# Making a weight piece's low part one piece earlier and moving eight gathered rows to a later stage

### Which function is being tuned?

```python
def reference(x, ...):
    ...
    y = jnp.concatenate([rms_norm(y_sb, out_norm_sb[layer]), rms_norm(y_sg, out_norm_sg[layer])], axis=-1)
    x = x + y @ w_out[layer]
    h2 = rms_norm(x, norm_ffn[layer])
    x = x + peer_ffn(h2, peer_w_query[layer], peer_sub_keys[layer], peer_u[layer], peer_v[layer])

def peer_ffn(h, w_query, sub_keys, expert_u, expert_v):
    ...
    q = rms_norm((hf @ w_query).reshape(t, PEER_HEADS, 2 * PEER_KEY_DIM))
    ...                                   # 16 experts of 16384 for each of 8 heads and each token
        u_sel = jnp.take(expert_u, idx, axis=0)
        act = jax.nn.gelu(jnp.einsum('tkd,td->tk', u_sel, hb).astype(jnp.float32), approximate=False) * gb
        v_sel = jnp.take(expert_v, idx, axis=0)
        return jnp.einsum('tk,tkd->td', act.astype(hb.dtype), v_sel)
```

### What was edited?

Two things change. First, three rows fewer are done beside the output pieces (26 for 29) and five fewer beside the query pieces (30 for 35); the eight go to the spread over the pieces from BOTH to LAST (158 for 150). Second, VectorE's low part of piece n+2, not only that of n+1, now stands ahead of the rows of piece n: in the output pieces behind the additions, in the query pieces behind the squares. The number of low parts and of rows stays the same.

```diff
@@ fill_rows
     for n in range(OUT_B, AHEAD - 1):
-        ROWS_AT[n] = 0 if n == QUERY_B - 1 else 1 if n == QUERY_B - 2 else 3 if n >= QUERY_B and n % 3 == 2 else 2
+        ROWS_AT[n] = 0 if n == QUERY_B - 1 else 1 if n == QUERY_B - 2 or n % 4 == 3 and n < QUERY_B else 2
@@ VectorE, output pieces
                     wait_piece(dve, n - 1)
                     for t in range(TB):
                         add_x1((n - OUT_B) // 4 - 1, t)
+                lo_upto(min(n + 2, QUERY_B))
                 rows_step(ROWS_AT[n])
@@ VectorE, query pieces
             for n in range(QUERY_B, AHEAD):
                 if n > QUERY_B and n % 4 == 0:
                     add_squares((n - QUERY_B) // 4 - 1)
-                lo_upto(min(n + 1, AHEAD - 1))
+                lo_upto(min(n + 2, AHEAD - 1))
```

### What does the profiler show before the change?

How to read it: one execution, slowest core, us unless ns; L and a number is a source line. 1 busy time by engine, 2 the same in 40 slices (tenths; PEclk the granted TensorE clock), 3 DMA queues, 4 the chain that set the end, 5 groups by cost and what they waited for, 6 DMA issues and landing times.

```text
span 2907.4 us, 43259 instructions
## 1 busy us (share of the span) xinstructions
PE 2776.5 (95%) x17757; PEld 2620.2 (90%) x17757; DVE 2156.7 (74%) x2888; ACT 1257.6 (43%) x1692; POOL 1517.5 (52%) x661
## 2 busy tenths in 40 slices
PE   8899999978998999999999899999999999999998
PEld 6687788866888999999999899999999999999998
DVE  7856646776787789989995677776677777777786
ACT  7656532447323333347774333333333333333331
POOL 0100253322342368862223787887867766777873
PEclk9999999989999999999999999999999999999999
DMA  9747638863897979998999899999999999999996
GB/s 373 279 161 274 231 137 350 342 226 136 336 380 294 352 278 351 341 347 338 374 359 378 323 369 372 345 375 366 363 369 359 370 371 344 363 380 365 389 358 243
DMA packets 188846, 949.47 MB, mean 327 GB/s; under 512 B 17712, under 2 KB 77152, under 8 KB 78912
## 3 DMA queue, kind: packets, MB, share of 16 engines
q1 hardware_dynamic: 116064, 485.54, 44.4%
q0 software_dynamic: 60848, 440.59, 39.3%
q10 hardware_dynamic: 11808, 21.70, 2.1%
HBM read 906.46 MB, written 41.22 MB: 326 GB/s over the span
## 4 chain that ended last, share of the span: by engine, by line
PE 73%; DMA 10%; DVE 7%; ACT 5%; POOL 2%; issue 2%; SPq 1%; DVEq 0%; ACTq 0%
PE ps L1795 14%; PE ps L2095 8%; PE ps L2094 8%; PE ps L2093 8%; PE ps L2162 8%; PE ps L2164 8%; PE ps L2163 8%; PE ps L1782 4%; DVE ring_lo L1177 3%; DMA rows<-peer_u_rows,idx_far 2%; PE ps L2136 2%; ACT ring_hi L734 2%; DMA g_in<-gelu_scratch 2%; POOL ring_lo L653 2%; DMA ring_raw<-peer_u 2%
## 5 line engine op out<-in xcount | busy, mean ns | idle before, releaser
L653 POOL TENSOR_TENSOR ring_lo<-ring_raw,ring_hi 128x2048 fp32r<-128x2048 f32 x207 | 972.1, 4696 | 542.6 <-ACT ring_hi L734 540.4
L734 ACT ACTIVATE ring_hi<-ring_raw 128x2048 fp32r<-128x2048 f32 x396 | 754.6, 1917 | 656.0 <-DMA ring_raw<-peer_u 229.0
L2162 PE MATMUL ps<-a_hi,ring_hi 128*128 128x304 f32 x2048 | 628.5, 307 | 37.0 <-POOL ring_lo L653 11.1
L2093 PE MATMUL ps<-bT_hi,ring_hi 128*128 128x304 f32 x2048 | 619.7, 303 | 3.7 <-POOL ring_lo L653 2.2
L2164 PE MATMUL ps<-a_hi,ring_lo 128*128 128x304 f32 x2048 | 623.1, 304 | 0.0
L2163 PE MATMUL ps<-a_lo,ring_hi 128*128 128x304 f32 x2048 | 620.3, 303 | 0.0
L2095 PE MATMUL ps<-bT_hi,ring_lo 128*128 128x304 f32 x2048 | 617.2, 301 | 0.0
L2094 PE MATMUL ps<-bT_lo,ring_hi 128*128 128x304 f32 x2048 | 615.7, 301 | 0.0
L1177 DVE TENSOR_TENSOR ring_lo<-ring_raw,ring_hi 128x2048 fp32r<-128x2048 f32 x193 | 465.0, 2427 | 114.0 <-ACT ring_hi L734 114.0
L2162 PEld LDWEIGHTS ps<-a_hi,ring_hi 128*128 128x128 f32 x2048 | 389.5, 190 | 43.4 <-issue 21.1
L688 POOL DMA_INDIRECT rows<-peer_u_rows,idx_far x128 | 211.8, 1655 | 412.2 <-DVE z_far L1425 360.7
(11 more groups left out here) (328 smaller groups left out, 3769.9 us busy)
## 6 DMA issues: line engine op xcount, KB each, us to landing
ring_raw<-peer_u SPq DMA_DIRECT2D x128, 1024.0 KB
ring_raw<-peer_v SPq DMA_DIRECT2D x128, 1024.0 KB
ring_raw<-w_in SPq DMA_DIRECT2D x80, 1024.0 KB
ring_raw<-w_out SPq DMA_DIRECT2D x32, 1024.0 KB
ring_raw<-w_query SPq DMA_DIRECT2D x32, 1024.0 KB
g_quad<-gates_scratch SPq DMA_DIRECT2D x32, 640.0 KB
gelu_scratch<-ahead ACTq DMA_DIRECT2D x72, 152.0 KB
g_in<-gelu_scratch SPq DMA_DIRECT2D x72, 152.0 KB
```

What stands on the lines that cost most here:

```text
L653: pool.tensor_tensor(ring_lo[s][:], ring_raw[s][:], ring_hi[s][:].bitcast(F32), ALU.subtract)\
L734: act.activation(ring_hi[place(n)][:], ring_raw[place(n)][:], ACT.Copy).then_inc(hi_ok[SLOT[n]], 1)
L2093: pe.matmul(dst, hi[:, e], bT_hi[:, k, 0:NEAR], start=(k == 0), stop=False)
L2162: pe.matmul(dst, hi[:, col], a_hi[:, par, e, :], start=(e == 0), stop=False)
```

### How long did it take before?

| | before |
|---|---|
| median of 3 runs | 2909.12 us (2902.98 to 2919.87) |
| profiled execution, its own time | 2909.12 us |
| span of the profile | 2907.4 us |
| TensorE matmul busy | 2776.5 us (95%) |
| VectorE busy | 2156.7 us (74%) |
| ScalarE busy | 1257.6 us (43%) |
| GpSimd busy | 1517.5 us (52%) |
| HBM traffic over the span | 326 GB/s |

### What did the forecast say?

The prediction took TensorE's waits for VectorE to cost time at 775 to 1055 us, and the late stage to have holes for part of the moved transfer. Sum: 2909 - 12 + 4 = 2901 us, range 2887 to 2917 us.

### Did it help?

Run time went up by 0.68%.

| | before | after |
|---|---|---|
| median of 22 runs each | 2900.93 us (2884.28 to 2919.87) | 2921.44 us (2905.26 to 2934.57) |
| ratio, 95% interval | | 1.0068 [1.0051, 1.0085] |
| span of the profile | 2907.4 us | 2935.4 us |

A forecast was written before the change was run, and what follows sets the result against it.

The forecast's parts named there:

- 4 us for eight rows more in the late stage: Last shared stage, 2100 to 2875 us: eight added rows, spread over 112 pieces, cost 4 us for later low parts and clock.
- the 22 us of transfer: Last shared stage: the eight rows bring 8.4 MB, 22 us at 381 GB/s, part of which fits into holes.
- the 345 GB/s of the stretch from 2340 to 2420 us: In the last shared stage: rate 345 GB/s with TensorE idle 5.5 us, so part of the transfer fits into holes.
- the prediction's strongest rival: Late stage already bound by transfers: pays 22 us, wins back only 6 us early, giving 2925 us; slower had chance 0.13.
- 12 us for the query and output pieces: Early stretch, 775 to 1055 us: about 12 us taken back from waits, clock, squares and time before the query pieces.
- TensorE's wait of 7.2 us for a low part: Early stretch, 775 to 1055 us: TensorE's longest wait for VectorE's low parts, 7.2 us, is taken back.
- the slow piece after it (10.07 us): Early stretch: the piece after the long wait takes 10.07 us against 8.44; 1.6 us of clock is taken back.
- The 2 us hoped for from TensorE's wait for VectorE's sums of squares: Early stretch, 775 to 1055 us: about 2 of the 5.7 us TensorE waits for the squares is taken back.
- The milder rival: VectorE blocks on a piece whose weights have not landed; early stretch gives back only 5 us, time near 2908 us; no separate chance.

### Why was the prediction wrong?

**The main cause.** The change moved 8.4 MB of gathered rows into a stage that was already bound by transfers, the last shared stage (BOTH). In the full change that stage took 791.5 us against 760.2, with the row move alone 784.0. With the full change but eight of that stage's gathers cut to 16 of 2048 columns, VectorE's passes kept, it took 762.9 us and the whole kernel 2903.2 us (ratio 1.0013 [0.9987, 1.0038]) instead of 2921.4 (1.0068 [1.0051, 1.0085]). With the passes cut instead and the gathers kept, the stage took 784.2 us and the kernel 2923.0 us (1.0077 [1.0053, 1.0101]). So the time hangs on the bytes and not on the time of VectorE's passes.

How late bytes become waits of TensorE is read from the traces and was not isolated by a run. TensorE waited 21.4 us for VectorE's low parts in that stage (9.5 before) and 13.4 us for GpSimd's (4.8 before). Behind every wait for VectorE stood a low part that ran beside one of GpSimd's and took 6.6 to 7.1 us instead of 2.28; of VectorE's 28 low parts there eight were that slow, four before the change, five with the gathers cut and six with the passes cut. In three of the six waits after the change VectorE had just stood 2.9 to 3.5 us before a row that had not landed. A row that lands late thus costs its own delay and can shift VectorE's low part into GpSimd's.

**What bounds the stage.** The stage lines give time, TensorE's busy time and rate. The bytes below are time x rate.

| kernel | rows gathered in full | stage, us | TensorE busy, us | GB/s | MB |
|---|---|---|---|---|---|
| before, eight gathers cut | 142 | 749.0 | 742.0 | 362 | 271.1 |
| before | 150 | 760.2 | 745.4 | 367 | 279.0 |
| order changed alone | 150 | 758.0 | 744.0 | 368 | 278.9 |
| order changed in the query pieces alone | 150 | 756.1 | 743.9 | 369 | 279.0 |
| full change, eight gathers cut | 150 | 762.9 | 745.4 | 365 | 278.5 |
| rows moved alone | 158 | 784.0 | 753.0 | 366 | 286.9 |
| full change, eight passes cut | 158 | 784.2 | 751.9 | 365 | 286.2 |
| full change | 158 | 791.5 | 755.0 | 361 | 285.7 |

The rate is 361 to 369 GB/s in every kernel. From 279 MB to 286 or 287 MB only the time grew: 24 to 31 us over the kernel before, about what 8.4 MB takes at 365 GB/s (23 us) plus some idle-and-clock loss in TensorE. From 271 to 279 MB it grew by 7 to 14 us, since below that TensorE's own 742 us is the bound. That is a knee, and the kernel before already stood on it: the same eight gathers cut from the kernel before saved 3 us (0.9988 [0.9966, 1.0010]). An estimate from the table says the same: to keep TensorE's own 745 us, the stage before had to move its 279 MB at 374 GB/s, and with 8.4 MB more it would have to move them at 386 GB/s, above the 381 GB/s of the best 80 us read before the change. The Trainium skill, page "DMA: Bandwidth & Descriptors", section "Specifications", gives about 358 GB/s as a core's share of the HBM and 368 as the vendor's derated figure; the stage averages here lie between 361 and 369, although a stretch of 80 us reached 381 GB/s. The Trainium skill, same page, section "Measured (HBM→SBUF, 128 partitions, SWDGE, issued from GpSimd)", has 425 GB/s for a transfer of 16 MB on a core whose neighbour is idle; this mix of loads and gathers comes nowhere near that over a stage.

**The step that failed.** The prediction charged 4 us for eight rows more in the late stage. It reckoned that the 22 us of transfer would for the most part fit into holes: it took 381 GB/s, the rate of the best 80 us, for what the stage can carry, and the 345 GB/s of the stretch from 2340 to 2420 us for such a hole. But that stretch had a DMA share of 0.93: the engines were nearly all taken. Its idle TensorE time was already a consequence of a transfer that came late, in the kernel before:

```profile
2363.24 15.80 DMA rows<-peer_u_rows,chosen
2379.04 2.25 issue
2381.29 2.29 DVE rows L1425
2383.59 0.96 DVE yT L1684 x3
2384.65 6.91 DVE ring_lo L1177
```

That low part cost TensorE 3.9 us of its 5.5 us of idle time there. Some room there was: after the change the same 80 us ran at 366 GB/s with a DMA share of 0.99 and 4.9 us of idle TensorE, but other stretches lost more. The question to ask was the average over the whole stage, 367 GB/s at a DMA share of 0.95, with TensorE idle 14.8 us. The term of 4 us measured 24 to 31 us in the stage. So the mechanism of the prediction's strongest rival was right: a late stage already bound by transfers that pays the full 22 us. The rival was too low only on the early side, where it allowed a gain of 6 us; the prediction gave a slower kernel a chance of 0.13.

**Against which time.** The prediction counted from 2909 us, the median of 3 runs. The median of 22 runs of that kernel is 2900.9 us. What it forecast was 8 us less than before; what was measured is 20.5 us more, by the medians.

**The early gain had the right size.** The prediction took 12 us for the query and output pieces; the profiles show 11.4 us (316.5 us down to 305.1). TensorE's wait of 7.2 us for a low part and the slow piece after it (10.07 us) went, as forecast. The 2 us hoped for from TensorE's wait for VectorE's sums of squares did not come in that execution: it stayed 5.7 us. That the sum agrees to 0.6 us is luck, since single profiles of the same early code differ by more: with the full change and eight late gathers cut these stretches took 300.1 us, without that wait, and with eight late passes cut 307.1 us, with it. With the rows alone moved they took 296.0 us, a gain of 20.5 us, and that wait was absent too. So the early gain of the full change lies between 9 and 16 us, and what decides on the wait for squares stays open.

**What the new order was worth.** The milder rival, that VectorE would stand before weights not yet landed, was partly right. VectorE waited for high parts 25.3 us in the query pieces after the change and 1.2 us before it, though TensorE no longer waited. With the order changed in both loops and the rows left, the kernel took 2909.0 us against 2903.1, ratio 1.0024 [1.0001, 1.0048]; with the rows alone moved 1.0037 [1.0019, 1.0054], against 1.0068 [1.0051, 1.0085] for both together. The order thus helped nothing in total and probably cost 0.2 to 0.3%, at the edge of what these intervals can tell. Its gain is visible in one place: with it the query pieces took 161.6 and 161.7 us in two kernels with the old rows, against 168.2 us twice without it. Where it costs was not settled: the deeper order in the query pieces alone measured 1.0006 [0.9975, 1.0036], and the output pieces without it varied by up to 5 us from one execution to the next.

**A loss that no term stood for.** The end of the kernel took 7.7 us longer, 62.2 against 54.5 us. It took 62.0 to 62.7 us in all four kernels with the rows moved and in the one with the order alone changed in both loops, and 54.2 to 54.5 us in the kernel before, in that kernel with eight gathers cut and in it with the deeper order in the query pieces alone. VectorE's last low part of the shared stage, before (start, duration):

```profile
2846.54 2.35 DVE L1438 SCALAR_TENSOR_TENSOR ps<-rows,a,ps 128x2048 f32<-128x2048 f32 x1 [1.68 <-DMA rows<-peer_v_rows,chosen]
...
2849.95 2.28 DVE L1177 TENSOR_TENSOR ring_lo<-ring_raw,ring_hi 128x2048 fp32r<-128x2048 f32 x1
```

GpSimd's low part in the same place, before:

```profile
2850.13 6.58 POOL L653 TENSOR_TENSOR ring_lo<-ring_raw,ring_hi 128x2048 fp32r<-128x2048 f32 x1
```

VectorE's, after the change:

```profile
2869.21 2.36 DVE L1438 SCALAR_TENSOR_TENSOR ps<-rows,a,ps 128x2048 f32<-128x2048 f32 x1 [3.51 <-DMA rows<-peer_v_rows,chosen]
...
2872.62 6.87 DVE L1177 TENSOR_TENSOR ring_lo<-ring_raw,ring_hi 128x2048 fp32r<-128x2048 f32 x1
```

The gathered row came 3.51 us late instead of 1.68, VectorE's and GpSimd's low parts then met the other way round (GpSimd's took 4.53 us), and TensorE waited 5.8 us. The same low part of VectorE took 6.85 to 6.92 us in all five kernels with the longer end and 2.28 us in all three with the shorter one. That goes with the meeting and not with the row alone, which with the order alone changed came only 1.97 us late; no run isolated it.

### What carries over to other kernels?

Before work is moved to a later stage, read that stage's average transfer rate and TensorE's idle time over its full length. If the rate there is the highest that the program sustains over a stage, expect every megabyte moved in to cost its own transfer time, as it did here, and take short stretches at a lower rate with a high DMA share for no free room. Bytes are best moved into a stage whose average runs below that rate, and not, as here, out of a stretch at 330 GB/s into one at 367 GB/s.

Change one thing at a time when two edits stand in one diff: here the rows alone measured 1.0037 and the order alone 1.0024, and each hid behind a local gain of its own.

### What did the hardware show that was not expected?

A subtraction of 128 x 2048 floats on VectorE took 2.28 us alone and up to 7.08 us in the kernel before while GpSimd did one of its own. GpSimd's took about 4.6 us, and 6.6 us where VectorE kept its 2.28. Which engine pays changed between two meetings that look alike. The Trainium skill, page "SBUF — State Buffer", section "Who interferes with whom", calls the pair of ports that the two share an exclusive lock and says that issue order decides which instruction blocks. The meeting before the change fits that, VectorE starting at 2849.95 us and taking 2.28, GpSimd at 2850.13 and taking 6.58. In the second the profile has VectorE 0.18 us ahead (2872.62 against 2872.80) and yet GpSimd, whose spans are rough in the profile, kept its 4.53 us; so small a lead can't be read from these rows. The 6.87 us are about the sum of 4.53 and 2.28.
